# Key and query norm of an attention layer: where VectorE ends a tile's norm, where TensorE sums its squares, and fourteen table loads less

**Trace summary.** How to read it: one execution, slowest core, us unless ns; L and a number is a source line. 1 busy time by engine, 2 the same in 40 slices (tenths; PEclk the granted TensorE clock), 3 DMA queues, 4 the chain that set the end, 5 groups by cost and what they waited for, 6 DMA issues and landing times.

```text
span 2983.7 us, 47466 instructions
## 1 busy us (share of the span) xinstructions
PE 2861.5 (96%) x21352; PEld 2315.4 (78%) x21352; DVE 1568.5 (53%) x2186; ACT 1045.4 (35%) x1332; POOL 184.9 (6%) x159
## 2 busy tenths in 40 slices
PE   7999999899899989999999999899999998999999
PEld 5878888678788877888766767678888786788887
DVE  7766554463677654323366665554344546454342
ACT  4225233343233225334243232242222447532221
POOL 0010000201322110000200000010000000100000
PEclk9999999999999999999999999899999999999999
DMA  7545554120000032222210111022322220222322
GB/s 280 216 169 192 199 179 173 66 99 30 16 3 3 17 109 79 100 96 99 81 68 33 44 43 43 15 98 83 110 95 80 102 85 0 85 98 69 123 81 67
DMA packets 41386, 270.67 MB, mean 91 GB/s; under 512 B 4576, under 2 KB 4832, under 8 KB 13280
## 3 DMA queue, kind: packets, MB, share of 16 engines
q1 hardware_dynamic: 40752, 266.11, 25.3%
q10 hardware_dynamic: 432, 1.54, 0.1%
HBM read 265.54 MB, written 2.10 MB: 90 GB/s over the span
## 4 chain that ended last, share of the span: by engine, by line
PE 87%; DVE 7%; ACT 4%; issue 1%; DMA 0%; POOL 0%; SPq 0%; DVEq 0%; ACTq 0%
PE ps L652 21%; PE ps L658 21%; PE ps L653 21%; PE ps L2143 6%; PE ps L2909 1%; PE ps L1708 1%; PE ps L1691 1%; PE ps L1702 1%; PE ps L2249 1%; DVE WL L408 1%; PE ps L2306 1%; PE ps L2300 1%; PE ps L2826 1%; PE ps L2813 1%; PE ps L2275 1%
## 5 line engine op out<-in xcount | busy, mean ns | idle before, releaser
L652 PE MATMUL ps<-HH,WH 128*128 128x512 f32 x1928 | 765.8, 397 | 21.3 <-ACT HH L628 19.7
L653 PE MATMUL ps<-HH,WL 128*128 128x512 f32 x1928 | 756.2, 392 | 0.0
L658 PE MATMUL ps<-HL,WH 128*128 128x512 f32 x1928 | 730.2, 392 | 5.3 <-DVE HL L859 3.6
L408 DVE TENSOR_TENSOR WL<-ST,WH 128x2048 fp32r<-128x2048 f32 (+3 forms) x230 | 464.5, 2021 | 233.2 <-ACT WH L400 233.0
L400 ACT ACTIVATE WH<-ST 128x2048 fp32r<-128x2048 f32 (+1 forms) x211 | 383.5, 1817 | 302.2 <-PE ps L658 281.6
L652 PEld LDWEIGHTS ps<-HH,WH 128*128 128x128 f32 x1928 | 365.4, 190 | 105.8 <-issue 27.6
L658 PEld LDWEIGHTS ps<-HL,WH 128*128 128x128 f32 x1928 | 364.6, 189 | 86.5 <-DVE HL L859 5.8
L653 PEld LDWEIGHTS ps<-HH,WL 128*128 128x128 f32 x1928 | 365.7, 190 | 79.1 <-issue 3.8
L652 PE MATMUL ps<-GH,WH 128*128 128x512 f32 x928 | 361.0, 389 | 0.0
L653 PE MATMUL ps<-GH,WL 128*128 128x512 f32 x928 | 361.0, 389 | 0.0
L658 PE MATMUL ps<-GL,WH 128*128 128x512 f32 x928 | 359.7, 389 | 0.0
(11 more groups left out here) (384 smaller groups left out, 3471.2 us busy)
## 6 DMA issues: line engine op xcount, KB each, us to landing
ST<-w_m SPq DMA_DIRECT2D x64, 1024.0 KB, 5.0
ST<-w_gu SPq DMA_DIRECT2D x44, 1024.0 KB, 4.8
ST<-w_ada SPq DMA_DIRECT2D x40, 1024.0 KB, 6.3
ST<-w_dn SPq DMA_DIRECT2D x32, 704.0 KB, 4.0
ST<-w_gin SPq DMA_DIRECT2D x16, 1024.0 KB, 4.8
ST<-w_cin SPq DMA_DIRECT2D x12, 1024.0 KB, 4.9
ST<-w_rkv SPq DMA_DIRECT2D x12, 1024.0 KB, 4.8
W<-w_ada SPq DMA_DIRECT2D x16, 512.0 KB, 16.9
```

Of the source, the lines that this page charges most:

```text
L408: o = e.tensor_tensor(WL[:, j % 3, cut], ST[:, pos % 3, cut], WH[:, j % 3, cut].bitcast(F32), ALU.subtract)
L652: e.matmul(ps[:, :], wh[:, k, cs], H[:, k, :], start=(k == 0), stop=False)
L653: e.matmul(ps[:, :], wl[:, k, cs], H[:, k, :], start=False, stop=False)
L658: o = e.matmul(ps[:, :], wh[:, k, cs], L[:, k, :], start=False, stop=(k == kt - 1))
```

**Timings so far.**

- median of 3 runs: 2983.51 us (2982.59 to 2988.61)
- the profiled execution: 2985.46 us, its span 2983.7 us
- mean granted TensorE clock: 0.985
- `kk`, from its first product to its last norm matmul: 2340.8 to 2402.6 us
- `vv`: 2402.6 to 2445.8 us
- `qq`, with the start of the attention: 2445.8 to 2508.9 us
- attention, from the first suffix sum to the output projection: 2508.9 to 2575.5 us

**Computes.**

```
k, v = split(rms_norm(h, kv_norm) @ w_kv, 2)
k = rms_norm(k.reshape(b, s, 8, 128), k_gain)          # norm over each head's 128 columns
q = rms_norm((hn @ w_q).reshape(b, s, 8, 128), q_gain)
z = q @ k^T * 128 ** -0.5                               # per head, strictly causal
att = exp(z + log_sigmoid(-z) + (suffix sums of log_sigmoid(-z)))
o = att @ v ; out = o @ w_out
```

**Change tried.** On DVE the order in a tile becomes: gain of tile m, the four of tile m - 1, sum of tile m. The weight split stands behind the sum of an even tile (behind the gain for tile 0). On ACT the logarithm and exponential of tile m follow its own square at once; only tile 0 of each stage loads the table. On PE the norm matmul of tile m stands inside the products of tile m + 1 (tile 0 and 1: inside tile 2), at the step k given by a table. For the queries the norm of tile 7 moves into the attention: its norm matmul to t = 0, DVE's sum to t = 1, ACT's pair to t = 2, the four to t = 4. SQ moves to a free place in memory, and the first scores wait for the gains that read their banks.

```diff
@@ tensor_dense
-        def tensor_dense(e, tag, H, L, high, low, after=None, hooked=True, begun=(0,), norm=None, first=0):
+        def tensor_dense(e, tag, H, L, high, low, after=None, hooked=True, begun=(0,), norm=None, first=0, amid=None):
...
                         tensor_group(e, tag, n, group, k, H, L, high, low)
+                        if amid and n:
+                            amid(group[0], k)
...
-        SQ = place("SQ", [P, 2, T], F32, ar_at + 49152)
+        SQ = place("SQ", [P, 2, T], F32, ar_at + 49152 + 10240)
...
+        NORM_AT = {(2, 2): 0, (2, 7): 1, (3, 6): 2, (4, 4): 3, (5, 4): 4, (6, 4): 5, (7, 4): 6}
+
+        def tensor_norm_amid(e, tag, m, k):
+            if (m, k) in NORM_AT:
+                tensor_norm(e, tag, NORM_AT[m, k])
+
         def scalar_norm(e, tag, m):
-            e.table("natural_log_exp_and_others")
+            if m == 0:
+                e.table("natural_log_exp_and_others")
...
@@ scalar_normed
                     if m == 1 and tag == "kk":
                         scalar_rms(e, "sb")
-                    if m:
-                        scalar_norm(e, tag, m - 1)
                     e.wait_ge(*mm.at(tag, m))
...
                     e.activation(SQ[:, m % 2, :], big.tile((tag, m))[:, :],
                                  ACT.Square).then_inc(*att_act.up(tag, "square", m))
+                    if m == 1:
+                        scalar_norm(e, tag, 0)
+                    if 0 < m < 7:
+                        scalar_norm(e, tag, m)
 
         def vector_normed(e, tag):
             into, gain = NORMED[tag]
             for n, j in enumerate(J[tag]):
-                vector_take(e, ("take", j))
                 for m in (2 * n, 2 * n + 1):
-                    if m == 1 and tag == "kk":
-                        vector_rms(e, "sb")
-                        e.wait_ge(*norm_vec.at("sb", "eps"))
-                    if m:
-                        vector_norm_sum(e, tag, m - 1)
-                        vector_norm(e, tag, m - 1)
                     e.wait_ge(*att_act.at(tag, "square", m))
                     e.tensor_scalar(into[:, m, :], big.tile((tag, m))[:, :], col(gain), None,
                                     ALU.mult).then_inc(*att_vec.up(tag, "gain", m))
+                    if m == 0:
+                        vector_take(e, ("take", j))
+                        continue
+                    if m == 1:
+                        if tag == "kk":
+                            vector_rms(e, "sb")
+                            e.wait_ge(*norm_vec.at("sb", "eps"))
+                        vector_norm_sum(e, tag, 0)
+                    vector_norm(e, tag, m - 1)
+                    if m < 7:
+                        vector_norm_sum(e, tag, m)
+                    if m % 2 == 0:
+                        vector_take(e, ("take", j))
 
         def tensor_attend(e):
...
+                    for m in range(4, 8):
+                        if t < 3 and big.tile(("qq", m)) is score_b.tile(("z", h, j)):
+                            e.wait_ge(*att_vec.at("qq", "gain", m))
...
+                if t == 0:
+                    tensor_norm(e, "qq", 7)
...
                     if j == 3:
+                        e.wait_ge(*att_vec.at("qq", 7, "sum"))
...
@@ scalar_attend
+                if t == 2:
+                    scalar_norm(e, "qq", 7)
...
@@ vector_attend
+                if t == 1:
+                    vector_norm_sum(e, "qq", 7)
+                if t == 4:
+                    vector_norm(e, "qq", 7)
...
@@ tensor_sb, scalar_sb, vector_sb
-            tensor_dense(e, "kk", HH, HL, split_high("kv"), split_low("kv"),
-                         lambda m: tensor_norm(e, "kk", m - 1) if m else None, norm="sb")
+            tensor_dense(e, "kk", HH, HL, split_high("kv"), split_low("kv"), norm="sb",
+                         amid=lambda m, k: tensor_norm_amid(e, "kk", m, k))
...
             tensor_dense(e, "qq", HH, HL, split_high("attn1"), split_low("attn1"),
-                         lambda m: tensor_norm(e, "qq", m - 1) if m else None)
-            tensor_norm(e, "qq", 7)
+                         amid=lambda m, k: tensor_norm_amid(e, "qq", m, k))
...
-            scalar_norm(e, "qq", 7)
...
-            vector_norm_sum(e, "qq", 7)
-            vector_norm(e, "qq", 7)
```

**Effect.** New time over old: 1.0018, so close to no change.

The changed kernel took 2988.45 us (median of 22 runs, 2982.15 to 2996.52), the kernel before, run beside it, 2982.09 (22 runs): a ratio of 1.0018, 95% interval 1.001 to 1.0026, that is 3.0 to 7.8 us slower. The forecast was 2988.7, with a range of 2983.5 to 2992.5.

The account below looks back on a forecast made before the run. PE held 87% of the chain, but DVE set the pace in mid-`kk` and mid-`qq`. Terms 2.4 - 0.2 + 3.0 = +5.2 us, from base 2983.51, gave 2988.7 us; range 2983.5 to 2992.5.

Parts of the forecast that it names:

- The ring: Keys and queries stages: DVE and ACT waiting on each other in turn, 14.16 us a pair of tiles, 0.98 more than 13.18.
- the three terms: Keys stage +2.4 us, queries stage -0.2 us, attention +3.0 us; sum +5.2 us.
- Table loads: ACT, sixteen loads become two: they run under the logarithm's wait for DVE's sum, 0 us, at most 1.28.
- `kk`, +2.4: Keys stage: late squares put tile 7's norm matmul at 2403.9 for 2401.54, +2.4 us, bounds 0 and 4.7.
- Moving the norm matmuls into later products gives PE a lead: Keys stage, PE: lead of 4.8 us at tile 2, 3.4 at tile 6, but it can't help at tile 7.
- `qq`, -0.2: Queries stage: last square 3.9 us late, way to the first suffix sum 4.1 shorter; -0.2 us, bounds -1.5 and +1.
- The seam: End of queries to attention: last square to first suffix sum takes 4.99 us for 9.06, 4.1 earlier.
- Attention, +3.0: Attention with tile 7's norm inside: 3.6 + 1.4 - 2.0 = +3.0 us, bounds -2.8 and +7.4.
- 1.4 (0 to 2.8): Attention: a slow stretch of PE's clock again falls partly under the wait for the norm, costing 1.4 us.
- PE's clock at 0.50 in `kk`: Keys stage: half of PE's full granted clock there was listed as a sign that the prediction is wrong.
- the rival of more slow clock: Keys stage and attention: PE's clock falls more often after waits; +9 us, 2992.5 us; chance 0.18.
- the faster rival: Keys and queries: next square not behind ACT's pair, so PE runs without waits; some 8 us faster, 2975.5; chance 0.07.

Follow-up runs that it names:

- e4: Kernel before with only fourteen of its sixteen ACT table loads removed, one left at the head of each stage: 2983.63 us, ratio 0.9998.
- e1: Changed kernel with ACT's square of the next tile ahead of the previous tile's logarithm and exponential: 2975.99 us, ratio 0.9976 to the kernel before.
- e2: Changed kernel with ACT's weight split right behind the odd tile's square, ahead of its logarithm: 2978.07 us, ratio 0.9989 to the kernel before.
- e8: Changed kernel with the norm matmuls of tiles 2 to 6 back behind the whole next tile's products: 2987.66 us, ratio 1.0016 to the kernel before.
- e3: Changed kernel with the norm of the queries' last tile back ahead of the attention: 2991.43 us, ratio 1.0034 to the kernel before.
- e6: Kernel before with only DVE's weight split moved behind the sum, where DVE waits for ACT: 2978.73 us, ratio 0.9979.
- e5: Kernel before with the queries' last norm moved into the attention, fourteen table loads gone and SQ's old place gone: 2977.17 us, ratio 0.9989.
- e7: e1 with the queries' last norm later in the attention (pair at t = 14, four steps at 15 and 16): 2968.76 us, 0.9945 of the kernel before.

**Why the prediction was right.**

The ring and the sum held: forecast +5.2 us, measured +4.1 between the four starts and 3.0 to 7.8 over all runs. That the forecast 2988.7 meets the measured 2988.45 to 0.3 us is luck: the base, 2983.51 from three runs, was 2982.09 over 22, and the three terms were off by +0.6, -0.5 and -1.1 us, which in part cancel. By its steps:

- **Table loads, 0:** shown by e4.
- **The ring, 14.16 for two tiles:** measured 14.0, since ACT's split exposes 1.80 us and not 1.92. The squares came where forecast: tile 2 of the keys at 2365.97 + 3.06 = 2369.03 (2368.9), tile 7 at 2399.97 + 3.06 = 2403.03 (2403.3). That this ring sets the time, and through which two pieces, is shown by e1 and e2.
- **`kk`, +2.4:** measured +2.97 (2401.45 + 3.06 - 2401.54). The step that was off is "Moving the norm matmuls into later products gives PE a lead", and that the lead doesn't matter. It compared the new lead with none; in the kernel before the norm matmul stood behind the whole next tile, 8 steps behind its square's product, so the change shortened the lead to 5. PE is held for the square of tile 6 with three steps more still to do, and gets to tile 7's norm matmul after that square is done; e8 gives 0.74 us of it back.
- **`qq`, -0.2:** measured -0.67. The seam is right to 0.1 us: 2508.07 - 2503.08 = 4.99 for 9.06 before. From the queries' first square to the last it is 2503.08 - 2456.38 = 46.70, before 2499.84 - 2456.54 = 43.30: 3.4 late and not 3.9, again by the shorter ring.
- **Attention, +3.0:** measured +1.86. The mis-sized term is "1.4 (0 to 2.8)" for the slow clock under the norm: with the norm inside, the five attentions are 68.4 us at mean clocks from 0.96 to 0.98, and the fifth unit stands at the same place, so in these runs it costs 0; none of them was at full clock throughout. How the price of the norm and the loss before divide is open: 1.9 against the kernel before (clock 0.96), 2.6 against e3 and e6 (0.97), and no run had the norm outside and the clock full.
- **PE's clock at 0.50 in `kk`**, named as a sign of being wrong, did appear. The sign was wrongly chosen, as the ring, and not PE, set the time there. PE's windows over the slow stretch in `kk` after, and at the same place of e8, where PE had waited 3.38 us instead of 4.05:

```profile
2366.70:2370.10 3.40, 3.40 (x6) 0.50 0.00 0
```

```profile
2375.80:2379.20 3.40, 3.34 (x13) 1.00 0.00 0
```

PE lost some 1.7 us of work there, and paid nothing for it: it waited again for tiles 4 and 6, whose squares the ring had set, at the same distances from the first square in both kernels (tile 4 at 30.27 and 30.29 us, tile 6 at 44.28 and 44.31). So the rival of more slow clock came true as a mechanism, and its price was 0. On the faster rival, e1 shows that its condition was the right one: with the square taken from behind the pair the ratio is 0.9976, 7.2 us (4.5 to 9.8) faster than before; the rival had 8.

**What to carry to other kernels.**

Draw the ring of waits through all engines' lists before you move a step to fill one engine's wait: here DVE's wait of 1.36 us a tile was filled, and the next square, ready but queued behind a logarithm and exponential that wait for DVE, closed a longer ring. Put what is ready ahead of what waits, on every engine in the ring, and put long independent work (a weight split) into the wait itself. A change that "does nothing" can be the sum of parts of both signs: the moved norm gave 2 to 3 us (e3, e5), the new ring and the norm matmuls' places took 7 (4.1 after, -3.0 in e5), and a better place for the square and for the moved norm made it 13 us faster than before between the four starts (e7; 12 to 20 by all runs).

**What the runs showed of the hardware.**

- The program ahead of `kk` is the same in all ten kernels, yet the first square of the keys stands anywhere from 2346.46 us (e5) to 2359.59 (e8). Much of the spread goes with the granted clock (mean 0.986 and 0.982 over these two executions). It is larger than most of the effects; parts of a trace between fixed starts agree to 0.1 us where the totals don't.
- After PE's wait of 4.05 us in `kk` the clock fell to 0.50, and so it did in e3 after one of 4.06; after 3.38 (e8) and 2.25 (e2) it did not. At the seam of e5 it was at 0.50 after a wait of 3.68. These few rows give no rule.
- The slow stretches stand at different places in the same program: from 1828.7 to 1842.2 us the clock was 0.50 in the kernel before and 1.00 in the changed one. The Trainium skill, "TensorE: Matmul & The Clock Gate", section "What's actually happening", says that the place of such a change varies from run to run; the traces agree.
